# Two transformer blocks in one kernel: the normed inputs start 64 bytes earlier in their rooms

## The edit

Six of the seven starts in the two rooms go from element 48 to element 32, and with them every writer and reader of these inputs. `rec` stays at 0. The inputs now begin on a multiple of 256 bytes in each partition (each row tile is 1024 bytes, so all eight of them do). Slabs, the tiles of their own, the order of the work and all waits are as before.

```diff
@@ two_blocks @@
-        START = {"x": 48, "rec": 0, "h1": 48, "h2": 48, "x2": 48, "a": 48, "h4": 48}
+        START = {"x": 32, "rec": 0, "h1": 32, "h2": 32, "x2": 32, "a": 32, "h4": 32}

         def home(room, name):

             return room[:, START[name]:START[name] + KT * T].rearrange("p (k t) -> p k t", k=KT)
```

## What the kernel has to compute

```python
hn = rmsnorm(h, norm_mix_g);  proj = hn @ w_in                      # block 1: gated attention + recurrence
h = h + concat([fox_out, rec]) @ w_out
h = h + memory_cross_attention(rmsnorm(h, norm_x_g), mem_n, w_xq, w_xkv, w_xo)
h = h + square(relu(rmsnorm(h, norm_ff_g) @ w1)) @ w2               # w1: 1024 x 4096
x = rmsnorm(h, final_norm_g)
h = rms_norm(x, norm_mix_pre);  proj = h @ w_in_2                   # block 2: differential attention,
...                                                                # pooling, memory, three gates
y_attn = a @ w_attn_branch;  y_pool = p @ w_pool_branch;  y_mem = m @ w_mem_branch
x = x + rms_norm((g0 * y_attn + g1 * y_pool + g2 * y_mem) @ w_out_2, norm_mix_post)
h2 = rms_norm(x, norm_ffn_pre)
up = causal_depthwise_conv(h2 @ w_up, conv_w, conv_b)               # w_up: 1024 x 5632
x = x + rms_norm((gelu(up[:, :2816]) * up[:, 2816:]) @ w_down, norm_ffn_post)
```

## Baseline

| | before |
|---|---|
| time, median of 3 | 936.17 us (935.48 to 943.33) |
| profiled execution | 939.44 us, span 937.7 us |
| TensorE matmul, busy | 913.3 us (97% of the span) |
| TensorE weight load, busy (overlaps) | 842.6 us (90%) |
| VectorE, ScalarE, GpSimd busy | 580.0, 496.5, 98.8 us |
| granted TensorE clock | 0.999 |
| DMA | 157.52 MB, mean 168 GB/s |

### One profiled run, no edit

One profiled execution on the slowest core, in us unless ns is written; L12 is line 12 of the kernel. 1 busy time (PEld: TensorE's weight loads), 2 busy tenths in 40 slices (PEclk: granted clock), 3 DMA queues, 4 the chain that ended last, 5 costly groups with the idle time before them and its releaser, 6 DMA issues.

```text
span 937.7 us, 16025 instructions
## 1 busy us (share of the span) xinstructions
PE 913.3 (97%) x6412; PEld 842.6 (90%) x6412; DVE 580.0 (62%) x762; ACT 496.5 (53%) x725; POOL 98.8 (11%) x148
## 2 busy tenths in 40 slices
PE   6999999999999999999989999999999999999997
PEld 6998998887987999988879988999999899999885
DVE  4674576654644766644365348868587588887643
ACT  5774645544654654533364446765543666666531
POOL 7202122200001000000040006001000200000000
PEclk9999999999999999999999999999999999999999
DMA  7865523225433665565527554444555476665641
GB/s 244 273 228 187 180 92 133 92 94 175 161 110 106 194 205 191 182 214 187 185 96 226 186 175 134 156 159 157 179 181 181 113 206 190 186 179 181 216 141 45
DMA packets 134803, 157.52 MB, mean 168 GB/s; under 512 B 3752, under 2 KB 113566, under 8 KB 134750
## 3 DMA queue, kind: packets, MB, share of 16 engines
q1 hardware_dynamic: 133085, 151.78, 50.7%
q0 software_dynamic: 1056, 3.93, 1.1%
q10 hardware_dynamic: 608, 1.06, 0.3%
HBM read 155.71 MB, written 1.05 MB: 167 GB/s over the span
## 4 chain that ended last, share of the span: by engine, by line
PE 89%; DVE 4%; ACT 3%; issue 1%; POOL 1%; DMA 1%; SPq 0%; DVEq 0%; POOLq 0%; ACTq 0%
PE tb L567 17%; PE tb L569 16%; PE tb L568 16%; PE acc L567 10%; PE acc L568 10%; PE acc L569 10%; PE tb L645 1%; DMA raw<-in_w_in 1%; PE acc L750 1%; ACT junk L1089 1%; DVE wlo L1485 1%; ACT whi L1062 1%; DVE xlo L1498 0%; PE tb L842 0%; PE acc L973 0%
## 5 line engine op out<-in xcount | busy, mean ns | idle before, releaser
L1485 DVE TENSOR_TENSOR wlo<-raw,whi 128x2048 fp32r<-128x2048 f32 (+1 forms) x143 | 326.8, 2289 | 239.6 <-ACT whi L1062 239.5
L567 PE MATMUL tb<-xhi,whi 128*128 128x256 f32 x1256 | 352.6, 281 | 0.6 <-DVE xlo L1498 0.3
L568 PE MATMUL tb<-xlo,whi 128*128 128x256 f32 x1256 | 350.1, 279 | 0.0
L569 PE MATMUL tb<-xhi,wlo 128*128 128x256 f32 x1256 | 350.0, 279 | 0.0
L1062 ACT ACTIVATE whi<-raw 128x2048 fp32r<-128x2048 f32 (+1 forms) x143 | 272.4, 1910 | 134.5 <-PE acc L569 112.0
L567 PEld LDWEIGHTS tb<-xhi,whi 128*128 128x128 f32 x1256 | 236.4, 188 | 1.9 <-issue 1.3
L569 PEld LDWEIGHTS tb<-xhi,wlo 128*128 128x128 f32 x1256 | 237.8, 189 | 0.0
L568 PEld LDWEIGHTS tb<-xlo,whi 128*128 128x128 f32 x1256 | 236.1, 188 | 0.1
L465 POOL TENSOR_SCALAR rs<-ss 128x1 f32<-128x1 f32 x16 | 7.6, 478 | 412.0 <-ACT junk L1089 411.7
L569 PE MATMUL acc<-whi,hid_lo 128*128 128x512 f32 x128 | 49.8, 389 | 0.0
L568 PE MATMUL acc<-wlo,hid_hi 128*128 128x512 f32 x128 | 49.8, 389 | 0.0
(11 more groups left out here) (330 smaller groups left out, 1404.7 us busy)
## 6 DMA issues: line engine op xcount, KB each, us to landing
raw<-in_w_in SPq DMA_DIRECT2D x42, 1024.0 KB, 5.1
raw<-in_w SPq DMA_DIRECT2D x32, 1024.0 KB, 5.2
raw<-in_w_up SPq DMA_DIRECT2D x44, 512.0 KB, 5.0
raw<-in_w_down SPq DMA_DIRECT2D x22, 512.0 KB, 4.0
raw<-in_w_xkv SPq DMA_DIRECT2D x8, 1024.0 KB, 5.3
raw<-in_w_out SPq DMA_DIRECT2D x8, 1024.0 KB, 5.0
raw<-in_w_mem_kv SPq DMA_DIRECT2D x4, 1024.0 KB, 5.1
raw<-in_w_xq SPq DMA_DIRECT2D x4, 1024.0 KB, 5.1
```

The lines of the kernel that those rows point to most:

```text
L567: pe.matmul(o, a_hi, b_hi, start=start, stop=False)
L568: pe.matmul(o, a_hi, b_lo, start=False, stop=False)
L569: return pe.matmul(o, a_lo, b_hi, start=False, stop=stop)
L1485: dve.tensor_tensor(wlo[:, n % RING, :m], raw[:, n % RING, :m], whi[:, n % RING, :m].bitcast(F32), ALU.subtract).then_inc(lo_ready, 1)
```

## Expected

TensorE was taken to bound the kernel end to end; the sum was 3768 matmuls times any change of pace, likeliest none, giving 937 us. Gain case 923.5 us, loss case 953 us; range 927 to 953 us in 8 of 10.

## Timing with the edit

New time over old: 1.0128, so slower.

| | before | changed |
|---|---|---|
| time, median (same comparison) | 938.39 us (935.48 to 943.33) | 949.79 us (949.61 to 951.08) |
| profiled execution, span | 937.7 us | 947.8 us |
| TensorE matmul, busy | 913.3 us | 923.7 us |
| narrow matmuls (4248), mean step of each slab times its matmuls | 494.4 us | 504.9 us |

The ratio is 1.0128 (95% interval 1.0096 to 1.016): slower by 1.3%. Note the spreads: the kernel before takes anything from 935 to 943 us, the changed one stays within 1.5 us.

The account below looks back on a forecast made before the run.

Parts of the forecast that it names:

- What one of these matmuls costs goes to the end nearly one to one.: Narrow-slab matmuls: TensorE is busy 913.3 of 937.7 us, so their cost reaches the end time nearly one to one.
- The pace isn't fixed, the address alone does not set it.: Narrow matmuls, same address: every 113 ns in w1, 118 in the convolution; something else switches a 4.5 ns level.
- 960 matmuls at the lower level, about 2800 at the higher, as the median says.: Of 3768 matmuls with a moved input, 960 (w1, attention branch) run at the faster pace, about 2800 at the slower.
- If the new start changes nothing, the time stays: 937 us: Likeliest case: moved starts leave the pace of the 3768 matmuls unchanged, 937 us; chance of within 1% 0.53.
- The streamed reads meet the weight reads or the other engines' accesses in every matmul, 3768 x 4.5 ns, 953 us: Slower side: all 3768 moved-input matmuls lose 4.5 ns to colliding accesses, ending at 953 us; chance of over 1% slower 0.35.

## Review

### Why the prediction was right in its range and wrong in its likeliest case

**The main cause of the measured +1.3%.** The change took the normed inputs to another distance from the weight slabs, 128 bytes modulo 256 instead of 192. At this distance TensorE starts one narrow matmul (128 x 128 weights, 256 columns of the input) every 118.7 ns; at the old one it had started 1776 of them every 113.3 ns and 1992 every 117.8 ns. 1776 x 5.4 ns + 1992 x 0.9 ns = 11.4 us; the stages that stream a moved input took 10.8 us longer (438.7 to 449.5), and the span 10.1 us. What shows that it is the distance and not the alignment named in the change: with every tensor moved by 64 bytes, so that the inputs were at their old place modulo 256 but at the new distance, the kernel took 951.0 us, as slow as the change (949.8); with every tensor of the kernel before moved by 192 bytes, so that the inputs did begin on multiples of 256 but at the old distance, it took 937.6 us, as fast as before (939.8 measured beside it). What shows that the other end of the distance is the slab: with the change kept and only `whi` and `wlo` moved, so that the old distance was back, no normed input was left at 118.7 ns. That kernel took 945.0 us and not 938, because other matmuls, which read the same slabs, got slower: the wide ones by 5.9 us, the memory's and the branches' by 2.4.

**"What one of these matmuls costs goes to the end nearly one to one."** Right. TensorE's busy time grew by 10.4 us and the span by 10.1.

**"The pace isn't fixed, the address alone does not set it."** Right, and it was the useful reading: the same kernel, from the same address, ran the first feed-forward (w1) at 113.3 ns and the convolution at 117.8. One distance allows two rhythms. Which of them a stretch falls into is settled where it starts and then holds until the stream is interrupted: in the kernel before, two narrow slabs in a row differ in level only where the second begins 0.3 us or more after the last start of the first, instead of 0.12. What picks it was not found. It is not the distance: the pool branch ran at 113.3 ns before and at 117.8 when all tensors were moved together.

**"960 matmuls at the lower level, about 2800 at the higher, as the median says."** Wrong. Counted slab by slab it was 1776 and 1992: most of the gates' slabs were at the lower level too. A median of 281 ns only says that more than half are high. The loss that was possible from falling to the higher level was thus nearly twice what was put down.

**"If the new start changes nothing, the time stays: 937 us", the likeliest case.** This is the step that failed. It had a chance of 0.53 for within 1%, against 0.35 for slower by over 1%, which came. The reason given was that a step of 113 ns for 256 columns leaves an aligned start only a part of each step to win. That speaks of a gain and says nothing of a loss. The step itself was at stake: two stages with the same shape and the same starts already differed by 4.5 ns, so it held something that the number of columns does not fix, and the change moved one of the things that it could be. The runs showed a loss of 5.4 ns on each of 1776 matmuls and of 0.9 ns on each of 1992, set by the distance to the slab.

**"The streamed reads meet the weight reads or the other engines' accesses in every matmul, 3768 x 4.5 ns, 953 us", the strongest way to the other side.** Right in kind and in its first half, 3 us too high. It named both a weight read and other engines. The traces tell them apart: in w1 before, steps that begin while VectorE works are 113.4 ns on average and those that begin while it is idle 113.3; in the changed kernel 118.6 and 118.7. For ScalarE it is 113.4 and 113.3, and 118.7 in both cases. A collision with the traffic of either would show there, and `raw`, into which the slabs are loaded, kept its place when moving `whi` and `wlo` alone took the slow step away; so the weight loads are left. How their reads and the streamed ones hold each other up, no run shows. That the sum came so near is luck in part: it took the 4.5 ns between the two rhythms of the old distance for the price of the new one, on every matmul, but those at 113.3 rose by 5.4 ns and those at 117.8 by only 0.9, 3.0 ns on average.

The Trainium skill, in "TensorE: Matmul & The Clock Gate", section "Step-by-step: what each phase is for", says that TensorE has two independent read ports, so that loading the next weights takes no read bandwidth from the running matmul. The runs here don't agree in full: with nothing changed but the place of the weight slabs, the step of the same streamed operand went from 118.7 to 113.3 or 117.8 ns. The same page of the Trainium skill, in the section "Back-to-back issue gap", puts the gap of an isolated matmul of 256 columns, with no weight load counted, at 262 cycles of the 2.4 GHz clock. By an estimate from that figure this is 109 ns; no stage here, with a weight load to each matmul, got under 113.3 ns.

### What to carry to other kernels

- Where TensorE runs without a break, read the step from start to start and compare the stages. If stages with the same shape take different steps (here 113.3 and 117.8 ns), where the streamed tensor and the weight tensor lie against each other is a thing to try, though it was not what parted these two stages: they had the same distance.
- Don't judge an alignment by the one tensor that is aligned. Move the other one, or everything together, and see which move the time follows; each is one padding tensor. A tensor that is streamed in one product and loaded as weights in another has a best place for each: moving the slabs alone rid the normed inputs of the 118.7 ns step and lost 5.9 us in the wide matmuls.
- Keep the two halves of a split operand at the same distance from their weights: with only the high half moved the kernel took 956.8 us, 7 us more than with both. Only these two distances, 128 and 192, were mixed.

### What the runs showed of the hardware

- The step of a 128 x 128 x 256 fp32r matmul, with one weight load to each, by the distance from slab to streamed operand modulo 256 bytes: 0: 120.0 ns; 64: 117.8, in one slab 113.3; 128: 118.7; 192: 113.3 or 117.8. With the whole layout shifted by 64 or 192 bytes the values didn't move. That the pattern repeats after 256 bytes, and not only after 512, is read from the tiles of their own: by the addresses, the memory's inputs lie 192 bytes after the slabs modulo 512 and those of the pool and memory branches 448, and both ran at 113.3 or 117.8; with the slabs moved they lay 256 and 0 after them, and both ran at 119.7 to 120.0.
- With 512 columns and the slab as the streamed operand, by the distance from weights to slab: 0: 227 ns; 64: 229 in `half_slab` and 233 in `row_slab`; 128: 232; 192: 233. The best distance there is not that of the narrow matmuls. Whether the order of the two operands in the address or their lengths make the difference was not tried.
- A rhythm once fallen into holds for more than a hundred microseconds: 22 slabs of the convolution, 1056 matmuls, at 117.8 ns each. At distances 192 and 64 two rhythms are possible; at 128 and 0 only one was seen. This fits the spread of the times, 932 to 944 us over all runs of the kernel before against 949.6 to 951.3 for the changed one and the one shifted by 64 bytes, but no traces of a short and a long execution of the same kernel were compared, so that link is argued and not shown.
